# FFN gate and up tiles: one product of 512 columns for the weights' high part, one PSUM bank for each tile

## The diff under test

In g3 to g21 of each FFN the high part of the weights meets both parts of `xt` in one product of 512 columns, which fills a whole bank: for each half of the tokens, 128 columns of high by high and 128 of high by low. The low part of the weights is added to the high by high columns in a product of 256. Gate and up tiles thus have a bank each, in turn over four banks (three in the first FFN, where a filler uses one). ScalarE copies the high by low columns ("cross") to SBUF and VectorE adds the other columns to them, once for gate and once for up; silu and the multiplication read the sums from SBUF. A new signal tells that the gate tile is done, so that its copy, addition and silu run while TensorE makes the up tile.

```diff
--- before.py
+++ after.py
@@ -157,6 +157,8 @@
     k.s_tr, k.s_xh, k.s_xl = sig("tr"), sig("xh"), sig("xl")
 
     k.s_sl, k.s_hf, k.s_hh, k.s_hl, k.s_dn = (sig(n) for n in ("sl", "hf", "hh", "hl", "dn"))
+
+    k.s_gh = sig("gh")
 
     k.s_sq, k.s_var, k.s_rt, k.s_xn = (sig(n) for n in ("sq", "var", "rt", "xn"))
 
@@ -560,8 +562,47 @@
     return (t[:, m % 3, :].rearrange("p (a t) -> p a t", a=2) for t in (k.hhi, k.hlo))
 
 
-def gate_bank(f):
-    return 4 + (f + 2) % 3
+def gate_bank(t, f, s):
+
+
+    banks = (6, 4, 5) if t == "f1" else (6, 7, 4, 5)
+    q = 2 * (f - 3) + s
+    b = banks[q % len(banks)]
+    old = q - len(banks)
+    if old >= 0:
+        return b, (t, 3 + old // 2, old % 2)
+    return b, (t, 2, b - 4) if b < 6 else None
+
+
+def wide_parts(k, b):
+
+    v = k.P[b][:, :].rearrange("p (a s t) -> p a s t", a=2, s=2)
+    return v[:, :, 0, :], v[:, :, 1, :]
+
+
+def wide_tensor(k, pe, u, b, s, rows_=(0, 8)):
+
+    wh, wl = weights(k, u)
+    own, _ = wide_parts(k, b)
+    for c in range(*rows_):
+        w = slice((s * 8 + c) * 128, (s * 8 + c) * 128 + 128)
+        mm(pe, k.P[b][:, :], wh[:, w], k.xt[:, c, :, :, :].rearrange("p a s t -> p (a s t)"), c == 0, False)
+        last = mm(pe, own, wl[:, w], k.xt[:, c, :, 0, :], False, c == 7)
+    return last
+
+
+def wide_scalar(k, act, event, b, cross, scale=1.0):
+
+    act.e.activation(cross.rearrange("p (a t) -> p a t", a=2), wide_parts(k, b)[1], ACT.Copy,
+                     scale=scale).then_inc(*k.s_tb.inc(*event))
+
+
+def wide_vector(k, dve, event, b, cross, out, scale=1.0):
+
+    dve.wait_ge(*k.s_tb.after(*event))
+    dve.e.scalar_tensor_tensor(out=out.rearrange("p (a t) -> p a t", a=2), in0=wide_parts(k, b)[0], scalar=scale,
+                               in1=cross.rearrange("p (a t) -> p a t", a=2), op0=ALU.mult,
+                               op1=ALU.add).then_inc(*k.s_tt.inc(*event))
 
 
 def down_tensor(k, pe, u, j, i, a, hs=(0, 1)):
@@ -595,17 +636,13 @@
         u = U + n
         pe.wait_ge(*k.s_lo.after(u))
         if kind == "g":
-            wh, wl = weights(k, u)
-            b = gate_bank(f)
-            if f >= 6:
-                pe.wait_ge(*k.s_hf.after(t, f - 3))
-            else:
-                pe.wait_ge(*k.s_tt.after(t, 2, 1))
             for s in range(2):
-                for c in range(8):
-                    w = slice((s * 8 + c) * 128, (s * 8 + c) * 128 + 128)
-                    last = mm3(pe, k.P[b][:, s * NT:(s + 1) * NT], wh[:, w], wl[:, w], k.xt[:, c, :, 0, :],
-                               k.xt[:, c, :, 1, :], c == 0, c == 7)
+                b, added = gate_bank(t, f, s)
+                if added is not None:
+                    pe.wait_ge(*k.s_tt.after(*added))
+                last = wide_tensor(k, pe, u, b, s)
+                if s == 0:
+                    last.then_inc(*k.s_gh.inc(t, f))
             last.then_inc(*k.s_used.inc(u))
         elif f < LAST_DOWN[0]:
             if f == 0:
@@ -648,14 +685,17 @@
         if kind == "g":
             if n < 3:
                 lead_scalar(k, act, t, u, n, k.cross[n])
-                act.wait_ge(*k.s_tt.after(t, n, 0))
-                gate = k.cross[n][:, 0, :]
             else:
-                act.wait_ge(*k.s_used.after(u))
-                gate = k.P[gate_bank(f)][:, 0:NT]
+                act.wait_ge(*k.s_gh.after(t, f))
+                wide_scalar(k, act, (t, f, 0), gate_bank(t, f, 0)[0], k.cross[f % 3][:, 0, :])
+            act.wait_ge(*k.s_tt.after(t, f, 0))
             if f >= 2:
                 act.wait_ge(*k.s_hf.after(t, f - 2))
-            act.e.activation(k.SL[:, f % 2, :], gate, ACT.Silu).then_inc(*k.s_sl.inc(t, f))
+            act.e.activation(k.SL[:, f % 2, :], k.cross[f % 3][:, 0, :], ACT.Silu).then_inc(*k.s_sl.inc(t, f))
+            if n >= 3:
+                act.wait_ge(*k.s_used.after(u))
+                act.wait_ge(*k.s_hf.after(t, f - 3))
+                wide_scalar(k, act, (t, f, 1), gate_bank(t, f, 1)[0], k.cross[f % 3][:, 1, :])
             act.wait_ge(*k.s_hf.after(t, f))
             if 3 <= f < NF - 1:
                 act.wait_ge(*hidden_used(k, t, U, f - 3))
@@ -676,10 +716,12 @@
         if kind == "g":
             if n < 3:
                 lead_vector(k, dve, t, n, k.cross[n], k.cross[n])
-                dve.wait_ge(*k.s_tt.after(t, n, 1))
-                up = k.cross[n][:, 1, :]
             else:
-                up = k.P[gate_bank(f)][:, NT:2 * NT]
+                for s in range(2):
+                    part = k.cross[f % 3][:, s, :]
+                    wide_vector(k, dve, (t, f, s), gate_bank(t, f, s)[0], part, part)
+            dve.wait_ge(*k.s_tt.after(t, f, 1))
+            up = k.cross[f % 3][:, 1, :]
             dve.wait_ge(*k.s_sl.after(t, f))
             if f >= 2:
                 dve.wait_ge(*k.s_hh.after(t, f - 2))
```

## What the kernel has to compute

```python
D_MODEL, SEQ, D_FF = 1024, 256, 2816

def swiglu(h, w_gate, w_up, w_down):
    return (jax.nn.silu(h @ w_gate) * (h @ w_up)) @ w_down

# first block
x = x + 0.5 * swiglu(rmsnorm(x, norm_ffn1[l]), w_ffn1_gate[l], w_ffn1_up[l], w_ffn1_down[l])
x = x + hybrid_mixer(...)
x = x + 0.5 * swiglu(rmsnorm(x, norm_ffn2[l]), w_ffn2_gate[l], w_ffn2_up[l], w_ffn2_down[l])
# second block, for each of two layers
x = layer_norm(ALPHA * x + 0.5 * swiglu_2(x, ffn1_w_gate[i], ffn1_w_up[i], ffn1_w_down[i]), ...)
...
x = layer_norm(ALPHA * x + 0.5 * swiglu_2(x, ffn2_w_gate[i], ffn2_w_up[i], ffn2_w_down[i]), ...)
```

## Baseline

| | before |
|---|---|
| time, median of 3 runs | 1670.52 us (1668.26 to 1670.56) |
| the profiled execution | 1672.64 us, span 1671.3 us |
| TensorE products busy | 1630.0 us (98%) |
| TensorE weight loads busy | 1497.0 us (90%) |
| VectorE busy | 945.5 us (57%) |
| ScalarE busy | 785.8 us (47%) |
| granted TensorE clock, mean | 0.986 |

### Its profile

One profiled execution on the slowest core, in us unless ns is written; L12 is line 12 of the kernel. 1 busy time (PEld: TensorE's weight loads), 2 busy tenths in 40 slices (PEclk: granted clock), 3 DMA queues, 4 the chain that ended last, 5 costly groups with the idle time before them and its releaser, 6 DMA issues. The chain is left out here.

```text
span 1671.3 us, 29837 instructions
## 1 busy us (share of the span) xinstructions
PE 1630.0 (98%) x13094; PEld 1497.0 (90%) x13094; DVE 945.5 (57%) x1202; ACT 785.8 (47%) x1044; POOL 129.6 (8%) x117
## 2 busy tenths in 40 slices
PE   7999999989999999999998999999999999999998
PEld 7999987778999999999997889999999998889997
DVE  6544462455644565455896576455745565574545
ACT  6444452444534454444664245444534455564443
POOL 0000020000000001000276201000020001001000
PEclk9999999969999999999999999999999999999999
DMA  7745452322655546554530046555555533345542
GB/s 278 275 177 179 179 201 77 126 76 98 243 194 181 181 167 214 178 198 177 181 127 4 21 176 235 178 191 186 202 194 182 184 149 140 140 177 203 197 177 76
DMA packets 40865, 280.67 MB, mean 168 GB/s; under 512 B 4794, under 2 KB 4794, under 8 KB 8864
## 3 DMA queue, kind: packets, MB, share of 16 engines
q1 hardware_dynamic: 39024, 272.40, 45.5%
q0 software_dynamic: 1712, 6.37, 1.1%
HBM read 277.14 MB, written 1.08 MB: 166 GB/s over the span
## 5 line engine op out<-in xcount | busy, mean ns | idle before, releaser
L231 PE MATMUL P<-xt,whi 128*128 128x256 f32 x5088 | 934.7, 285 | 4.4 <-ACT whi L205 1.6
L231 PEld LDWEIGHTS P<-xt,whi 128*128 128x128 f32 x5088 | 803.5, 193 | 19.0 <-issue 9.0
L231 PE MATMUL P<-xt,wlo 128*128 128x256 f32 x2544 | 703.1, 284 | 0.0
L219 DVE TENSOR_TENSOR wlo<-raw,whi 128x2048 fp32r<-128x2048 f32 x245 | 559.8, 2290 | 99.1 <-PE P L231 76.9
L205 ACT ACTIVATE whi<-raw 128x2048 fp32r<-128x2048 f32 x245 | 467.4, 1908 | 145.5 <-PE P L231 119.5
L231 PEld LDWEIGHTS P<-xt,wlo 128*128 128x128 f32 x2544 | 489.6, 192 | 0.0
L687 DVE TENSOR_TENSOR AR<-P,AR 128x256 f32<-128x256 f32 x114 | 48.4, 425 | 332.7 <-ACT AR L658 332.7
L658 ACT ACTIVATE AR<-P 128x256 f32<-128x256 f32 x114 | 43.8, 384 | 352.5 <-PE P L231 352.5
L231 PE MATMUL P<-whi,hh 128*128 128x512 f32 x504 | 197.9, 393 | 0.0
L231 PE MATMUL P<-wlo,hh 128*128 128x512 f32 x504 | 196.8, 390 | 0.0
L231 PE MATMUL P<-whi,hl 128*128 128x512 f32 x504 | 196.1, 389 | 0.0
(11 more groups left out here) (226 smaller groups left out, 919.0 us busy)
## 6 DMA issues: line engine op xcount, KB each, us to landing
raw<-ws SPq DMA_DIRECT2D x249, 1024.0 KB, 4.8
gb<-gains SPq DMA_DIRECT2D x14, 512.0 KB, 7.1
AR<-by_distance POOLq DMA_DIRECT2D x1, 3072.0 KB, 19.3
x<-x_in SPq DMA_DIRECT2D x2, 512.0 KB, 4.0
AR<-mem_in POOLq DMA_DIRECT2D x1, 1024.0 KB, 5.4
AR<-gains SPq DMA_DIRECT2D x2, 512.0 KB, 4.8
out<-x SPq DMA_DIRECT2D x2, 512.0 KB, 2.6
cs<-cst SPq DMA_DIRECT2D x1, 737.0 KB, 14.4
```

What stands on the lines that cost most here:

```text
L219: dve.e.tensor_tensor(k.wlo[n % NLO][:, :], k.raw[u % NRAW][:, :], k.whi[n % NHI][:, :].bitcast(F32), ALU.subtract).then_inc(*k.s_lo.inc(u))
L231: return pe.e.matmul(o, l, r, start=start, stop=stop, skip_group_check=True)
```

## Forecast, written ahead of the run

TensorE's pace was taken to bound the 114 gate and up units; 1824 blocks at 0.348 instead of 0.360 us save 22 us, with the added copies and additions fitting idle time, giving 1648 us, between 1641 and 1655.

## Timing with the edit

About level: a run takes 0.48% less time than it did.

The changed kernel takes 1662.23 us (median of 4 runs, 1659.63 to 1663.82) against 1670.54 us before: a ratio of 0.9952, with a 95% interval from 0.9935 to 0.9969. That is 8.3 us less, and the interval allows 5.2 to 10.9 us (1670.5 x 0.0031 and x 0.0065). The kernel is faster, as forecast, but by less than half of the 22 us that the prediction had worked out, and the time lies above its range of 1641 to 1655 us. The spans of the two profiled executions differ by 1671.3 - 1660.9 = 10.4 us.

A forecast was written before the change was run, and what follows sets the result against it.

The forecast's parts named there:

- faster, as forecast: Whole kernel: a time below that of the kernel before, chance 0.93, with same at 0.02 and slower at 0.05.
- the 22 us that the prediction had worked out: Gate and up units: 16 blocks in 114 units, 1824 x 0.012 = 22 us saved, all on the path.
- a block takes 0.228 + 0.120 = 0.348 us: Changed gate and up units: one 512-column and one 256-column product take 0.348 us a block instead of 0.360.
- The reason given for the gain: TensorE: each product has a fixed part of 0.012 us, since twice the columns cost that much less than two products.
- TensorE was the bound: In the 114 gate and up units TensorE is busy without a gap, at a granted clock of 1.00.
- The copies and additions on ScalarE and VectorE: Per unit, two copies of 0.37 us and two additions of 0.42 us fit idle time of 3.1 and 2.9 us.
- The feared waits: Copies or additions stuck behind weight splits make TensorE wait for a bank or weights: 0.3 us a unit, 34 us, kernel 1683 us.

## Review

### Why the prediction was wrong in size

**The cause.** The change saves 8.3 us (1662.23 against 1670.54 us, 5.2 to 10.9 by the interval) where 22 us were forecast, because TensorE takes 0.353 us for a block when a product of 512 columns and one of 256 alternate one by one, and not the 0.348 us that the sum of their paces gives. A block is one product of the weights' high part, 512 columns, and one of the low part, 256 columns. With the same products in groups of eight, nothing else touched, the kernel took 1650.6 us, and in groups of two 1651.9 us, beside 1670.3 and 1671.9 us before: 20 us won each time, at 0.348 us a block. Over 1824 blocks, the difference of 0.005 us is 9 us, and another 1.6 us was lost in down units, as told below. That leaves 11 us of the 22. The 3 us from there to the measured 8.3 no run accounts for; they may be noise, as a kernel with the same pace (the narrow product read and written in one piece) saved 11.1 us.

**The failing step** was "a block takes 0.228 + 0.120 = 0.348 us". Both figures were right, each for a row of equal products: 0.228 from down units, all 512 columns wide, and 0.120 from gate units, all 256 wide. The step took for granted that they add up in any order. In alternation the narrow step was 0.11 to 0.12 us, but the wide one rose to 0.23 to 0.24. That 0.348 came true in groups of two is in part luck: there the wide step was 0.235 and the narrow one 0.11, and the two misses cancel. So in the changed kernel 1824 blocks won 0.007 us each, 13 us, instead of 0.012, 22 us.

**A term that was missing.** Down units, untouched by the change, grew from 5.46 to 5.50 us behind alternating products, 1.6 us over the 54 of them with 24 products. With the wide products in groups of two they took 5.45. The prediction looked at no unit but the changed ones.

**The reason given for the gain was wrong too**, though the figure held in groups. It was a fixed part of 0.012 us for each product, beside its columns. With the third product of a block in the old kernel cut from 256 to 128 columns, the block still took 0.347 instead of 0.360 us, where a price by columns would have given 0.306. So the columns do not set the pace of such short products. The reading that fits is that new weights do, three sets in 0.347 us or 0.116 us a set on average, while a product of 512 is paced by its columns at 0.227 us. Merging two of 256 would then turn two steps of 0.120 bound by weights into one of 0.227 bound by columns, and win 0.013 us. That weights are the bound is argued and not shown: no run changed the number of weight loads alone. The table of isolated gaps in the Trainium skill, "TensorE: Matmul & The Clock Gate", section "Back-to-back issue gap", has 262 and 518 cycles for 256 and 512 columns, 109 and 216 ns at 2.4 GHz; the traces have 120 and 227, and they decide.

**What held.** TensorE was the bound, at a granted clock of 1.00, and nearly all of what its pace won reached the end: 11 us by the units, 10.4 us between the spans of the profiled executions, 8.3 us (5.2 to 10.9) between the medians. The copies and additions on ScalarE and VectorE cost little: with the products cut again to 256 columns and all the rest of the change kept, the pair of gate units took 11.51 us against 11.52, and the kernel 1671.9 against 1670.3 us, a ratio of 1.0013 (1.0001 to 1.0026), so 0.2 to 4.3 us. The feared waits did not come: no wait for a bank stands in the trace, and TensorE's waits for the high part of weights are 2.2 us instead of 1.6, none of them ahead of a changed unit.

**What else was excluded.** Other engines: five blocks during which VectorE and ScalarE stood still took 0.352 us each in the changed kernel. DMA: 16 blocks at a DMA share of 0.91 took 5.64 us, 16 at 0.23 took 5.65. The split reads and writes of the narrow product: in one piece, the pair of gate and up units took 11.29 us, as with the change as it stands. The change between the buffers of high and low weights: with both products from the high buffer, 11.29 us again.

**What stays open** is what inside TensorE makes strict alternation slower than groups of two. The records show only starts of products and loads, with ends that are modelled. Only the orders one by one, two by two and eight by eight were run. That groups of eight win 20 us where 114 units x 0.19 us give 21.7 lies within the interval (16.9 to 22.0 us). The 2 us of the kernel with its products cut again was not followed up.

### What to carry to other kernels

Where TensorE is the bound, measure the pace of a sequence as it will run, and not as the sum of paces from rows of equal products. If wide and narrow products must be mixed, try issuing them two and two (or more) before going one by one: here the kernel took 1651.9 us in groups of two and 1662.2 us one by one, so that reordering alone was worth as much again as the merge. And look at the units behind the changed ones, since part of the cost was paid there.

### What was not expected of the hardware

- Alternating products of 512 and 256 columns, each with new weights of 128 columns, took 0.353 us a pair; the same in groups of two or eight took 0.348 us.
- Products of 256 columns with new weights start 0.120 us apart, and a mixture with a third of them at 128 columns 0.116 us on average: with a sixth of the columns gone, only 4% of the time went.
- A row of products of 512 columns starts slower behind other widths: eight of them took 1.84 us behind narrow products and 1.81 us behind wide ones, and a down unit of 24 took 5.45 us behind groups of two, 5.46 behind products of 256 columns, and 5.50 behind strict alternation or behind 256, 256 and 128 columns in turn.
